# Splitting the issue of compression pages between SyncE's queue and ScalarE's queue

## The edit

ScalarE's queue issues pages 2 and 3 of every group of four; SyncE's keeps pages 0 and 1. ScalarE issues its pages of groups 0 and 1 after the copies of the input projection's column tiles and ahead of the last rows of keys and values (`turned_rows(2)`), and those of group `step + 2` behind its copy of group `step`. Each issuer waits for the same turning of the group that held the buffer.

```diff
--- before.py
+++ after.py
@@ -269,6 +269,19 @@
             names = list(jobs)
             k = names.index(name)
             return jobs[names[k + 1]] if k + 1 < len(names) else total
+
+        def cmp_pages(eng, step, first, end):
+
+            p_, r = divmod(step, 8)
+            b, pg4 = divmod(r, 2)
+            kind, half = divmod(p_, 2)
+            if step >= 2:
+                eng.wait_ge(s_tr, PAGE_AT[step - 2] + 2)
+            for k in range(first, end):
+                at = (half * 4 + b) * PAGES + pg4 * 4 + k
+                page = eng.value_load(PTB[0:1, at:at + 1], min_val=0, max_val=79)
+                eng.dma_start(PGS[step % 2][:, k, :],
+                              A[f"cache_{'kv'[kind]}_cmp"][0][ds(page, 1)].rearrange("o t k d -> (o t) (k d)")).then_inc(s_pg[step % 2], 16)
 
         def turned(eng, upto):
 
@@ -702,16 +715,7 @@
                 sp.dma_start(RING[:, j, :].rearrange("p (l f) -> p l f", l=8), w1[:, 8 * j:8 * j + 8, :]).then_inc(s_slab[j], 16)
 
             for step in range(32):
-                p_, r = divmod(step, 8)
-                b, pg4 = divmod(r, 2)
-                kind, half = divmod(p_, 2)
-                if step >= 2:
-                    sp.wait_ge(s_tr, PAGE_AT[step - 2] + 2)
-                for k in range(4):
-                    at = (half * 4 + b) * PAGES + pg4 * 4 + k
-                    page = sp.value_load(PTB[0:1, at:at + 1], min_val=0, max_val=79)
-                    sp.dma_start(PGS[step % 2][:, k, :],
-                                 A[f"cache_{'kv'[kind]}_cmp"][0][ds(page, 1)].rearrange("o t k d -> (o t) (k d)")).then_inc(s_pg[step % 2], 16)
+                cmp_pages(sp, step, 0, 2)
                 if step == 1:
                     for j in (0, 2, 1, 3):
                         w1_slab(0, j)
@@ -1551,12 +1555,20 @@
                         for kt in range(CT):
                             act.wait_ge(s_yl, kt + 1)
                             act.activation(MIX[:, CT + kt, :], MIX[:, CT + kt, :], ACT.Silu, bias=CONVP[:, kt, 33:34]).then_inc(s_y, 1)
+            act.wait_ge(s_ptb, 16)
+            turned(act, end_of("gsmp"))
+            act.wait_ge(s_cv, CT)
+            act.wait_ge(s_gm, 1)
+            for step in range(2):
+                cmp_pages(act, step, 2, 4)
             turned_rows(2)
 
 
             def pages_turned(step):
                 for kv in range(KV):
                     turned_tile(PAGE_AT[step] + kv, lambda k: page_job(step, kv))
+                if step + 2 < 32:
+                    cmp_pages(act, step + 2, 2, 4)
 
             def outputs(p_):
```

## The computation

```python
PAST_LEN, PAGE_SIZE, N_KV_HEADS, HEAD_DIM = 1024, 128, 2, 128
BLOCK_CMP, STRIDE_CMP, CMP_HID = 32, 16, 256

def compress(rows, pe, w1, b1, w2):
    B, L, KV, DH = rows.shape
    n_chunk = L // STRIDE_CMP
    c = rows[:, :n_chunk * STRIDE_CMP].reshape(B, n_chunk, STRIDE_CMP, KV, DH)
    w1r = w1.reshape(BLOCK_CMP, DH, CMP_HID)
    lead = jnp.einsum('bnlkd,ldf->bnkf', c + pe[:STRIDE_CMP, None, :], w1r[:STRIDE_CMP])
    trail = jnp.einsum('bnlkd,ldf->bnkf', c + pe[STRIDE_CMP:, None, :], w1r[STRIDE_CMP:])
    hid = jax.nn.gelu(lead[:, :-1] + trail[:, 1:] + b1)
    return jnp.einsum('bnkf,fd->bnkd', hid, w2)
...
def with_past(pool, new):
    old = pool[page_table].reshape(B, -1, N_KV_HEADS, HEAD_DIM)
    return jnp.concatenate([old, new], axis=1)
kc_all, vc_all = with_past(pool_kc, kc), with_past(pool_vc, vc)
kcc = compress(kc_all, cmp_k_pe, cmp_k_w1, cmp_k_b1, cmp_k_w2)
vcc = compress(vc_all, cmp_v_pe, cmp_v_w1, cmp_v_b1, cmp_v_w2)
```

## The kernel as it stood

| | us |
|---|---|
| median of 3 runs | 3529.93 |
| lowest, highest | 3529.3, 3535.41 |
| profiled execution, its own time | 3542.26 |
| its span in the profile | 3540.4 |
| PE busy | 3319.6 (94%) |
| PEld busy | 2661.4 (75%) |
| DVE busy | 1572.1 (44%) |
| ACT busy | 364.7 (10%) |
| POOL busy | 50.6 (1%) |

### Profiler output for the unedited kernel

One profiled execution on the slowest core, in us unless ns is written; L12 is line 12 of the kernel. 1 busy time (PEld: TensorE's weight loads), 2 busy tenths in 40 slices (PEclk: granted clock), 3 DMA queues, 4 the chain that ended last, 5 costly groups with the idle time before them and its releaser, 6 DMA issues.

```text
span 3540.4 us, 41195 instructions
## 1 busy us (share of the span) xinstructions
PE 3319.6 (94%) x14754; PEld 2661.4 (75%) x14754; DVE 1572.1 (44%) x3220; ACT 364.7 (10%) x861; POOL 50.6 (1%) x79
## 2 busy tenths in 40 slices
PE   6999999799987789997989999999999999999997
PEld 4888887577644468856868888888888888888876
DVE  2699011144552133332254454455455445547456
ACT  2000011111341110012100000000000000000003
POOL 0000001100000000000000000000000000000002
PEclk8999999799997899999889999999999999999999
DMA  5222222332004442164122232223223222313212
GB/s 174 60 72 71 74 60 93 100 96 84 1 1 159 128 144 74 49 216 139 48 86 81 65 101 83 71 71 107 75 66 96 83 71 76 102 61 105 76 55 91
DMA packets 309662, 306.91 MB, mean 87 GB/s; under 512 B 12664, under 2 KB 295932, under 8 KB 307759
## 3 DMA queue, kind: packets, MB, share of 16 engines
q1 hardware_dynamic: 302586, 283.01, 25.5%
q0 software_dynamic: 2928, 18.69, 1.5%
q10 hardware_dynamic: 4032, 3.67, 0.4%
HBM read 291.36 MB, written 23.14 MB: 89 GB/s over the span
## 4 chain that ended last, share of the span: by engine, by line
PE 88%; DVE 3%; SPq 3%; DMA 2%; ACT 2%; issue 2%; POOL 0%; DVEq 0%; ACTq 0%; POOLq 0%
PE ps L878 53%; PE ps L847 18%; PE ps L1104 5%; PE ps L842 3%; PE ps L1287 2%; PE ps L871 1%; PE ps L1143 1%; PE ps L1252 1%; SPq L734 1%; SPq L735 1%; PE ps L1374 1%; PE ps L975 0%; PE ps L1131 0%; PE ps L1132 0%; DMA weight_ring<-in_cache_v_win 0%
## 5 line engine op out<-in xcount | busy, mean ns | idle before, releaser
L847 PE MATMUL ps<-xT_region_b,weight_ring 128*128 128x272 f32 x2560 | 588.1, 393 | 1.9 <-DVE region_c L1790 1.1
L847 PEld LDWEIGHTS ps<-xT_region_b,weight_ring 128*128 128x128 f32 x2560 | 486.4, 190 | 102.3 <-ACT v_tok L1513 1.3
L878 PE MATMUL ps<-xT_region_b,weight_ring 128*128 128x272 f32 x2112 | 501.7, 394 | 9.8 <-DVE xT_region_b L2293 9.8
L878 PEld LDWEIGHTS ps<-xT_region_b,weight_ring 128*128 128x128 f32 x2112 | 403.4, 191 | 93.6 <-issue 10.3
L878 PE MATMUL ps<-region_c,weight_ring 128*128 128x272 f32 x1536 | 370.6, 393 | 0.0
L878 PE MATMUL ps<-region_f 128*128 128x272 f32 x1408 | 339.9, 395 | 5.5 <-DVE region_f L1821 5.5
L878 PEld LDWEIGHTS ps<-region_c,weight_ring 128*128 128x128 f32 x1536 | 291.6, 190 | 60.1 <-issue 0.5
L878 PEld LDWEIGHTS ps<-region_f 128*128 128x128 f32 x1408 | 269.4, 191 | 61.8 <-DVE region_f L1821 6.0
L878 PE MATMUL ps<-region_f,weight_ring 128*128 128x272 f32 x1088 | 262.0, 395 | 6.3 <-DVE region_f L1808 4.9
L878 PEld LDWEIGHTS ps<-region_f,weight_ring 128*128 128x128 f32 x1088 | 208.4, 192 | 50.3 <-issue 5.3
L1473 ACT ACTIVATE ext<-ps 128x272 f32<-128x272 f32 x100 | 39.7, 397 | 1660.1 <-PE ps L878 1660.1
(11 more groups left out here) (318 smaller groups left out, 3415.5 us busy)
## 6 DMA issues: line engine op xcount, KB each, us to landing
weight_ring<-in_w_ffn_gate SPq DMA_DIRECT2D x44, 1024.0 KB, 4.9
weight_ring<-in_w_ffn_up SPq DMA_DIRECT2D x44, 1024.0 KB, 4.9
weight_ring<-in_w_in SPq DMA_DIRECT2D x36, 1024.0 KB, 5.2
weight_ring<-in_w_ffn_down SPq DMA_DIRECT2D x64, 512.0 KB, 4.1
weight_ring<-in_w_out SPq DMA_DIRECT2D x16, 1024.0 KB, 5.3
weight_ring<-in_w_ffn_down SPq DMA_DIRECT2D x32, 384.0 KB, 3.6
region_f<-in_cache_k_cmp SPq DMA_DIRECT2D x64, 128.0 KB, 2.0
region_f<-in_cache_v_cmp SPq DMA_DIRECT2D x64, 128.0 KB, 2.0
```

Of the source, the lines that this page charges most:

```text
L847: mm = pe.matmul(PS[:, 2 * j + h, 0:HALF], lhs(kt), rhs(kt, h), start=(kt == 0), stop=(kt == n - 1))
L878: mm = pe.matmul(prod(k, r), lhs[:, t, :], rhs[:, t, :], start=(t == 0), stop=(t == m - 1))
```

## A guess before measuring

PE was taken to pace nearly the whole kernel, but SyncE's page issue to bound the stage ahead of the compression matmuls. The terms -9.6 + 3.0 - 1.0 = -7.6 us led to 3522.5 us, range 3516.5 to 3528.5.

## On the chip

New time over old: 0.9985, so close to no change.

| | before | after |
|---|---|---|
| median of 20 runs, us | 3536.62 | 3531.03 |
| lowest to highest, us | 3529.3 to 3542.07 | 3524.74 to 3539.4 |
| profiled execution, its own time, us | 3542.26 | 3537.74 |
| its span, us | 3540.4 | 3535.9 |

The ratio of after to before is 0.9985 with a 95% interval of 0.9978 to 0.9992: 5.3 us faster, between 2.8 and 7.8, which is less than 0.2%. Over 20 runs the kernel before has a median of 3536.62 us, 6.7 us above that of the 3 runs that stood ahead of the prediction.

The account below looks back on a forecast made before the run.

Parts of the forecast that it names:

- the groups between the matmuls: Later groups, after the first compression matmul: they turn every 6.6 us, slower than either way of issuing, so no gain claimed.
- the loop's gain: Page turning ahead of the compression matmuls: with two issuers, 30.7 us falls to about 21 us, a gain of 9.6 us.
- the forecast 5.9: Two-buffer loop, two groups: first issue 0.8 us after the turn, second 1.1 later, 2.03 landing, 1.97 turning, 5.9 us.
- The forecast's other 3.4 us: Beginning of the page loop: ScalarE copies between its issues, so the third and fourth group start uneven; 3.4 us.
- the cost of the start: First group: ScalarE's four early page issues delay its copy, the store behind it and VectorE's copy; 3.0 us charged.
- the wait for the page behind two weight slabs: Later stall where SyncE's pages queue behind two slabs: two fewer pages save about 1 us.
- The three terms: Loop, start and slab wait for the whole kernel: -9.6 + 3.0 - 1.0 = -7.6 us.
- The chance of 0.55 for faster: Whole kernel: chance given to a faster result, beside 0.38 for same and 0.07 for slower.

## Looking back

### Why the prediction was half right

**What made the difference.** The kernel became 5.3 us faster (ratio 0.9985, 0.9978 to 0.9992) because two queues instead of one issue the pages of the eight groups that are turned (transposed by TensorE) before the first compression matmul: from VectorE's copy of group 0 to its copy of group 7 it took 23.6 us instead of 30.75 us, 7.1 us less. ScalarE's four page issues ahead of its last key/value rows, the early issue, gave 1.7 us back. Another 0.4 us came from one wait later on, for pages that SyncE issues behind two weight slabs. That makes 7.1 - 1.7 + 0.4 = 5.8 us by the traces, inside the timed interval of 2.8 to 7.8 us. With ScalarE sharing only groups 2 to 7, and no early issue, the kernel took 3528.03 us, ratio 0.9971 (0.9955 to 0.9987); with it sharing only groups 8 to 31, 3536.11 us, ratio 0.9997 (0.9989 to 1.0006). The gain is ahead of the first compression matmul.

Between the same two traces another 0.75 us lies in the first twelve compression matmuls, 5.96 us before and 5.21 us after, with a granted clock of 0.52 and 0.59 of full speed. It is not counted above: over eight traces these twelve took 4.9 to 5.9 us in the four kernels with two queues in the loop and 5.4 to 6.0 us in the four others. Whether part of it belongs to the change is open.

**Right: where, why and the sign.** The prediction said that TensorE waits there for pages at SyncE's pace of 1.09 us each, that a second issuer takes the stage off that pace, that the loop of two buffers binds next, that the early issue delays the start, and that the groups between the matmuls hardly count. The traces show each of these. Two readings in it were loose without effect on the sum: of the 31 pages issued in 33.90 us only 24 belong to the six waiting groups, and the first group's turn took 2.04 us, not half of 3.62 us.

**Wrong: the loop's gain, 9.6 us forecast and 7.1 us measured.** The forecast took the landing time of a page, 2.03 us, from the kernel before, where a page is issued every 1.09 us. With two queues twice as much is issued in that time, and the last page of a group took 3.44, 3.16 and 3.19 us to land where TensorE waited for it; the median went from 2.0 to 2.8 us on SyncE's queue and 2.7 us on ScalarE's. With the early issue alone, where the loop has one issuer again, SyncE's median is 2.0 us again. From the changed kernel's chain of waits the round for two groups is 0.7 us to the first issue, 1.1 to the second, 3.16 for landing and 1.98 for the turn: 7.0 us, and not the forecast 5.9. VectorE's copies of groups 1, 3, 5 and 7 came 7.6, 7.1 and 7.0 us apart, 21.7 us where three forecast rounds are 17.7 us. The forecast's other 3.4 us, for the beginning of the loop, were 1.9 us. So 4.0 us too little in the rounds less 1.5 us too much at the beginning leave the 2.5 us.

That a page lands later when both queues issue is shown. In the kernel that shares only groups 2 to 7, ScalarE's pages take 2.7 us and SyncE's pages alone behind them 2.0 us, in one trace. Why it lands later is argued. The Trainium skill, in "DMA: Bandwidth & Descriptors", section "Issuing engines are not separate DMA queues", states that transfers started by different engines run on the same 16 DMA engines and interleave, so that a second issuing engine saves only its share of the sequencer's time. The trace agrees: the issue time of a group went from 4.4 us to 2.2 us on each queue, while landing rose by 0.7 to 0.8 us. The same section calls the issue time usually small beside the transfer; here a page took 1.09 us of its queue against 2.03 us of landing, and that is why splitting it paid at all. Of the 1.09 us the load's own issue is 0.33 us; reading the page number takes 0.27 us and the register work on it 0.15 us.

**Wrong: the cost of the start, 3.0 us forecast and 1.7 us measured.** The forecast let ScalarE's copy of key/value rows move by 3.5 us and passed 3.0 us of it on, through the store of these rows, to VectorE's last copy, which waits for that store to land. The copy moved by 2.9 us, from 1.87 us behind the projection copy (ScalarE's copy of the last projection tile) to 4.73 us. The step that failed is the store. GpSimd issues it, in two parts of 0.54 us each, and before the change it stood behind the two parts of the rows before it: it began at 662.4, 1.4 us after ScalarE's copies had ended at 661.0. After the change those rows had been stored meanwhile, and it began at 663.16, 0.3 us after they had ended at 662.87. So 1.1 of the 2.9 us went where the store had waited anyway, and VectorE's copy moved by 1.7 us, from 6.70 to 8.39 us behind the projection copy, and group 0 with it. In all three traces with the early issue group 0's copy comes after 10.6 us, in all five without it after 8.9 to 9.0 us.

**Wrong: the wait for the page behind two weight slabs, 1 us forecast and 0.4 us measured.** The last page was issued 1.8 us earlier behind the first slab (3.54 us instead of 5.37 us) and then took 5.62 us to land instead of 4.18 us. It landed 0.8 us behind the second slab, and 1.5 us behind it before, so the slabs ahead of it on the same queue set most of the time, as far as landings can show it.

**Wrong: the number itself, by its base.** The three terms gave -7.6 us where the traces give -5.8 us and the timing -5.3 us. They erred in different directions, 2.5 us too much gain in the loop, 1.3 us too much cost at the start and 0.6 us too much gain at the slabs, so that the sum came closer than its parts is partly luck. Subtracting 7.6 us from 3529.93 us, the median of three runs, gave 3522.5 us and a range to 3528.5 us; but over 20 runs the unchanged kernel's median is 3536.62 us, and the changed kernel's 3531.03 us lies above the range. Of the miss of 8.5 us, 6.7 us are the base and the rest the terms: the same sum from 3536.62 us would have given 3529.0 us. The three runs themselves reached 3535.41 us, so a range that ended at 3528.5 us left no room for the base. The chance of 0.55 for faster rested on a forecast gain of 7.6 us, hardly more than the 6.1 us between the lowest and the highest of these three runs.

**What was checked and is not the cause.** In the first pair of traces the changed kernel led by 7.9 us at the samples' attention (1.0 us of it from before the stage of the pages) and by 4.3 us at the output projection, though the change doesn't touch the code between. Of these 3.6 us, 1.5 us went ahead of the first value matmul and 2.1 us behind it. Over eight traces the part ahead, from the first score matmul of the selected keys, took 81.3 to 84.9 us, and the unchanged kernel alone 82.1 and 84.9 us. The part behind, up to the output projection, took 94.7 to 101.7 us, and both values of its last piece, 27.5 and 29.1 us, came in kernels with and without the change, among them in the unchanged kernel itself. That piece moves with TensorE's granted clock: the 32 matmuls of the norm took 7.88 us in one trace of the unchanged kernel, at a granted clock of 1.00 of full speed, and 9.46 us in the other, at 0.82. Whether a smaller effect hides in that scatter is open; the timed interval leaves at most 3 us for it (5.8 less 2.8), or 4 us if the first twelve compression matmuls count as well.

### What to carry to other kernels

- When a queue's issue pace bounds a stage, a second issuing queue takes away issue time and nothing else. Price the loop that is left with a landing time for the doubled traffic, not with the one measured at the old pace: 2.0 us became 2.7 to 3.4 us here.
- Don't put page issues ahead of work that other engines wait for. Four of them cost 1.7 us; leaving groups 0 and 1 to the idle SyncE avoids it, and this stage then took 34.2 us instead of 36.4 us (0.5 us of that from a shorter loop in that trace). Ask also what the delayed work would have waited for anyway: here a store queue hid 1.1 us of 2.9 us.
- A gain of 0.15% is under the scatter of single traces. Cut the stage at marks that every variant has, and compare those pieces; take the base from enough runs that its own spread is in the range.

### What the runs showed of the hardware

- A 128 KB page issued on one queue every 1.09 us landed in 2.0 us (median); with SyncE's and ScalarE's queues issuing together the medians were 2.8 and 2.7 us.
- ScalarE's queue issues a page at the same pace as SyncE's: four in 3.55 us from the start of the first issue to the end of the last. Its own copies stand still meanwhile: the next one began 2.9 us later than without these issues.
- SyncE's 1.09 us per page are 0.33 us for the load's issue and 0.27 us for the read of its page number from a table in on-chip memory; 0.15 us of register work stand between them, and the rest are short steps.
- Two pages fewer behind two slabs of 1 MB on the same queue let the last page land 0.4 us earlier and not the 1.8 us by which it was issued earlier.
- Identical code gave 7.88 us and 9.46 us for the same 32 matmuls in two executions, at a granted clock of 1.00 and 0.82 of full speed; six traces sorted themselves by the change and two more undid it.
